# Forget and decay of the next head in steps between the chunks, and two stage openings reordered

**Profile.** The page is one execution under the profiler, slowest core; times in us unless marked ns, Lnnn a source line. Parts: engine busy times, 40 slices in busy tenths (PEclk is TensorE's granted clock), DMA queues, the critical chain, the costliest instruction groups (busy, mean ns, idle before and its releaser), DMA issues. The chain is left out here.

```text
span 2730.8 us, 44109 instructions
## 1 busy us (share of the span) xinstructions
PE 2399.2 (88%) x17523; PEld 1991.4 (73%) x17523; DVE 1264.2 (46%) x2229; ACT 1037.9 (38%) x1472; POOL 699.9 (26%) x529
## 2 busy tenths in 40 slices
PE   8989799987996995888869999998989969999980
PEld 7967456667994884877758999997557747777770
DVE  1033356645524753643333221211455148888866
ACT  1000167664214333455441221210112247777754
POOL 2231045533323221643411122220004401011003
PEclk9989779998997997999979899999998989999995
DMA  4353710003100003100021131112121069999976
GB/s 136 92 159 118 159 68 2 1 4 116 46 25 6 2 2 130 63 25 32 9 97 62 43 128 46 46 46 86 47 93 72 1 253 370 392 394 394 402 292 256
DMA packets 86059, 321.80 MB, mean 118 GB/s; under 512 B 14638, under 2 KB 35774, under 8 KB 65974
## 3 DMA queue, kind: packets, MB, share of 16 engines
q1 hardware_dynamic: 64550, 265.94, 27.0%
q10 hardware_dynamic: 12752, 28.14, 3.1%
q0 software_dynamic: 8608, 25.65, 2.6%
HBM read 281.14 MB, written 42.74 MB: 119 GB/s over the span
## 5 line engine op out<-in xcount | busy, mean ns | idle before, releaser
L2990 DVE TENSOR_TENSOR ex_low<-ex_raw,ex_high 128x2048 fp32r<-128x2048 f32 x138 | 308.7, 2285 | 23.7 <-ACT ex_high L2986 23.1
L2986 ACT ACTIVATE ex_high<-ex_raw 128x2048 fp32r<-128x2048 f32 x138 | 256.3, 1910 | 23.3 <-ACT o L3180 15.4
L173 PE MATMUL ps<-hx_high,hx_w 128*128 128x344 f32 x576 | 190.1, 330 | 3.2 <-PEq L1757 3.2
L174 PE MATMUL ps<-hx_high,hx_w 128*128 128x344 f32 x576 | 187.7, 326 | 0.0
L175 PE MATMUL ps<-hx_low,hx_w 128*128 128x344 f32 x576 | 187.3, 325 | 0.0
L1036 POOL TENSOR_SCALAR np_z<-np_z,np_sm 128x640 f32<-128x640 f32 (+12 forms) x128 | 125.5, 1005 | 231.5 <-DVE np_sm L1002 231.5
L3001 PE MATMUL ps<-ex_high,ex_xh 128*128 128x512 f32 x368 | 150.4, 409 | 8.3 <-DVE ex_xl L3224 8.3
L3002 PE MATMUL ps<-ex_high,ex_xl 128*128 128x512 f32 x368 | 147.1, 400 | 0.0
L3003 PE MATMUL ps<-ex_low,ex_xh 128*128 128x512 f32 x368 | 147.0, 399 | 0.0
L173 PE MATMUL ps<-cv_high,dnp_w 128*128 128x344 f32 x384 | 123.6, 322 | 23.6 <-DVE cv_low L165 23.6
L3082 POOL DMA_INDIRECT o<-scratch_s_x,ex_row x23 | 41.0, 1782 | 387.5 <-DMA ex_row<-scratch_s_row 376.8
(11 more groups left out here) (593 smaller groups left out, 6068.9 us busy)
## 6 DMA issues: line engine op xcount, KB each, us to landing
ex_raw<-in_w_eg SPq DMA_DIRECT2D x46, 1024.0 KB, 7.1
ex_raw<-in_w_eu SPq DMA_DIRECT2D x46, 1024.0 KB, 9.3
ex_raw<-in_w_ed SPq DMA_DIRECT2D x46, 1024.0 KB, 9.7
hx_raw<-in_w_mb SPq DMA_DIRECT2D x16, 768.0 KB, 4.4
scratch_s_rows<-o ACTq DMA_DIRECT2D x23, 512.0 KB, 8.6
dnp_w<-in_w_dn SPq DMA_DIRECT2D x16, 512.0 KB, 3.4
hg_raw<-in_w_hg SPq DMA_DIRECT2D x16, 512.0 KB, 3.4
ns_pg<-in_cache ACTq DMA_DIRECT2D x32, 192.0 KB, 2.6
```

Source lines behind the costliest of these rows:

```text
L173: pe.matmul(out, w[:, 0, k, :], x.high[:, k, tokens], start=first, stop=False)
L174: pe.matmul(out, w[:, 1, k, :], x.high[:, k, tokens], start=False, stop=False)
L2986: act.activation(self.high[:, q], self.raw[:, q], ACT.Copy).then_inc(self.high_done[q], 1)
L2990: eng.tensor_tensor(self.low[:, q], self.raw[:, q], self.high[:, q], ALU.subtract).then_inc(self.low_done[q], 1)
```

**Timings so far.**

| | before |
|---|---|
| time, median of 3 runs | 2734.68 us (2732.07 to 2740.47) |
| the profiled execution: time, span | 2732.5 us, 2730.8 us |
| TensorE matmul busy | 2399.2 us (88%) |
| VectorE, ScalarE, GpSimd busy | 1264.2, 1037.9, 699.9 us |
| mean granted TensorE clock | 0.922 |
| delta rule's projection, from its first product to its last | 634.0 to 816.9 us |
| third branch, from its first transfer to its last chunk's state update | 1052.5 to about 1400 us |

**Task.**

```python
def _trunk_layer(x, ...):
    (nsa_q, nsa_kv, nsa_g, dn_qkv, dn_a, dn_b, dn_g,
     hg_q, hg_f, hg_i, hg_g, merge) = _split(x @ w_in, IN_SPLITS)
    ...
    o_b, conv_new, dn_new = _deltanet_mixer(dn_qkv, dn_a, dn_b, dn_g, ...)
    o_c, hg_new = _hgrn2_mixer(hg_q, hg_f, hg_i, hg_g, hg_state, lb, hg_norm_w)

def _hgrn2_mixer(q_raw, f_raw, i_raw, gate_raw, s0, lb, norm_w):
    f = lb + (1.0 - lb) * jax.nn.sigmoid(f_raw)
    logf, k = jnp.log(f), 1.0 - f
    o, s_new = _gla_scan(q, k, v, logf, s0)
    return _gated_rmsnorm(o, gate_raw, norm_w), s_new

def _gla_scan(q, k, v, logf, s0):          # per chunk, with the state S
    G = jnp.cumsum(fc, axis=-2)
    attn = jnp.einsum('bhtk,bhsk,bhtsk->bhts', qc, kc, dec)
    o = jnp.einsum('bhtk,bhkv->bhtv', qc * jnp.exp(G), S) + jnp.einsum('bhts,bhsv->bhtv', attn, vc)
    S = S * jnp.exp(G[:, :, -1])[..., None] + jnp.einsum('bhsk,bhsv->bhkv', kc * jnp.exp(G[:, :, -1:] - G), vc)
```

**Change tried.**

- Third branch, heads: `forget` (ScalarE) is cut into four steps and `decay` (VectorE) into three. For the next head they now run after chunks 0, 1, 2, 5 and after chunks 3, 4, 5 of the loop, not ahead of it.
- Third branch, opening: the token loads move to SyncE's queue, between the two first weight loads; the squares of the norm move from ScalarE to VectorE, ahead of the token splits; the four norm sums get banks of their own where they can; TensorE computes two thirds of tile 0 quarter by quarter between the sums.
- Delta rule's projection: weight 0, then the tokens, then weight 1 go out on SyncE's queue; tile 0 is computed quarter by quarter as the low parts come.

```diff
@@ project, SyncE
+            sp.dma_start(wb[:, 0], wt[0]).then_inc(w_here[0], 16)
+            if stage is not None:
+                x.load(sp, stage)
+            sp.dma_start(wb[:, 1], wt[1]).then_inc(w_here[1], 16)
             if decays:
                 decays.sync(sp)
-            with sp.Fori(0, ntiles // 2) as i:
+            with sp.Fori(1, ntiles // 2) as i:
@@ project, TensorE
-            if stage is not None:
-                x.wait(pe)
...
+                for q, ks in x.pieces():
+                    pe.wait_ge(x.s["low"], q + 1)
+                    for n in range(NW):
+                        for k in range(ks.start, ks.stop):
+                            mm = product(pe, ps[:, n, 0:W], w2[:, 0], x, k, third(n), k == 0, k == KT - 1)
+                mm.then_inc(z_ready, 1)
@@ hgrn2
-            DN = 2
+            DN = (0, 2, 4, 0)
...
+            FORGET, DECAY = (0, 1, 2, 5), (3, 4, 5)
...
                 sp.dma_start(raw[:, 0], dr["w_hg"][4 * F]).then_inc(s["raw0"], 16)
+                x.load(sp, stage)
                 sp.dma_start(raw[:, 1], dr["w_hg"][4 * Q]).then_inc(s["raw1"], 16)
@@ hgrn2, TensorE
+                def as_it_comes():
+                    pe.wait_ge(s["split"], 1)
+                    for q, ks in x.pieces():
+                        pe.wait_ge(x.s["low"], q + 1)
+                        for n in range(2):
+                            for k in range(ks.start, ks.stop):
+                                mm = product(pe, ps[:, PROJ + n, 0:W], w2[:, 0], x, k, third(n), k == 0, k == KT - 1)
+                            if ks.stop == KT:
+                                mm.then_inc(s["projected"], 1)
...
-                for t in range(2):
-                    for n in range(NW):
-                        whole(t, n)
+                sums(0)
+                sums(1)
+                as_it_comes()
+                sums(2)
+                sums(3)
+                whole(0, 2)
+                for n in range(NW):
+                    whole(1, n)
+                pe.wait_ge(s["dln"], H4)
@@ hgrn2, ScalarE
-                for d in range(H4):
-                    act.activation(rd[d], od[:, d, 0:TP], ACT.Square).then_inc(s["dsq"], 1)
                 x.take_high(act, stage)
...
+                logarithm(0)
+                logarithm(1)
+                copy(0, 0)
+                copy(0, 1)
+                logarithm(2)
+                logarithm(3)
...
                     if more:
                         copy(nxt + 2, 2)
-                        forget(h + 1)
                     for i in range(NBLK):
                         n = h * NBLK + i
                         act.wait_ge(s["ou"], n + 1)
                         act.activation(o[:, h, i * BLK:(i + 1) * BLK], ps[:, KTB + n % 2, 0:P], ACT.Copy).then_inc(s["oc"], 1)
                         if more and i < 6 and i % 2:
                             copy(nxt + 3, i // 2)
+                        if more and i in FORGET:
+                            forget(h + 1, FORGET.index(i))
@@ hgrn2, VectorE
+                for d in range(H4):
+                    dve.tensor_tensor(rd[d], od[:, d, 0:TP], od[:, d, 0:TP], ALU.mult).then_inc(s["dsq"], 1)
                 x.take_low(dve, stage)
...
-                    if h + 1 < H4:
-                        decay(h + 1)
                     for i in range(NBLK):
                         n = h * NBLK + i
                         dve.wait_ge(s["ou"], n + 1)
                         dve.scalar_tensor_tensor(S[:, h, :], S[:, h, :], eg[:, i:i + 1], ps[:, VT + n % 2, 0:P], ALU.mult, ALU.add).then_inc(s["Su"], 1)
+                        if h + 1 < H4 and i in DECAY:
+                            decay(h + 1, DECAY.index(i))
```

More of the change, by code:

```diff
@@ L224, in _, with whole @@
         def _(pe):
+            third = lambda n: slice(n * W, (n + 1) * W)
+            def whole(j):
+                for n in range(NW):
+                    for k in range(KT):
+                        mm = product(pe, ps[:, 3 * j + n, 0:W], w2[:, j], x, k, third(n), k == 0, k == KT - 1)
+                mm.then_inc(z_ready, 1)
             pe.sem_inc(z_ready, 2)
-            if stage is not None:
-                x.wait(pe)
             if opening:
                 opening.tensor(pe)
-            with pe.Fori(0, ntiles // 2) as i:
+            pe.wait_ge(w_split, 3)
+            pe.wait_ge(z_copied, 1)
+            if stage is None:
+                whole(0)
+            else:
+                for q, ks in x.pieces():
[3 more added lines that the diff above has]
+                            mm = product(pe, ps[:, n, 0:W], w2[:, 0], x, k, third(n), k == 0, k == KT - 1)
+                mm.then_inc(z_ready, 1)
+            pe.wait_ge(w_split, 4)
+            pe.wait_ge(z_copied, 2)
+            whole(1)
+            with pe.Fori(1, ntiles // 2) as i:
                 for j in range(2):
@@ L233, in _ @@
                     pe.wait_ge(z_copied, 2 * i + j + 1)
-                    for n in range(NW):
[L235 to L238, removed]
+                    whole(j)
         @block.scalar
@@ L246, in _ @@
             if stage is not None:
-                x.load(act, stage)
                 x.take_high(act, stage)
@@ L1997, in piece @@
                     for k in range(4 * part, 4 * part + 4):
-                        if u == 0 and k % 2 == 0:
-                            pe.wait_ge(x.s["low"], k // 2 + 1)
                         mm = product(pe, out, w2[:, t % 2], x, k, third(n), k == 0, k == KT - 1)
@@ L2002, in piece, with sums @@
                         mm.then_inc(s["projected"], 1)
+                def as_it_comes():
[7 more added lines that the diff above has]
+                                mm.then_inc(s["projected"], 1)
+                def sums(d):
+                    pe.wait_ge(s["dsq"], d + 1)
+                    if d == 3:
+                        pe.wait_ge(s["dln"], 1)
+                    for n in range(2):
+                        mm = pe.matmul(ps[:, DN[d] + n, :], c.ones[:], rd[d][:, n * 512:(n + 1) * 512], start=True, stop=True)
+                    mm.then_inc(s["dss"], 1)
                 def whole(t, n):
@@ L2063, in _ @@
                                 pe.wait_ge(s["Su"], NBLK * h)
-                            else:
-                                pe.wait_ge(s["dln"], H4)
                             pe.wait_ge(s["copied"], NW * (4 * h + 3))
@@ L2121, in copy, with forget @@
                                    scale=P ** -0.5 if kind == Q else 1.0).then_inc(s["copied"], 1)
-                def forget(h):
+                def forget(h, step):
                     k = z[:, h % 2, F]
[L2125 to L2134, removed]
+                    if step == 0:
+                        if h:
+                            act.wait_ge(s["G"], h)
+                        act.wait_ge(s["copied"], NW * (4 * h + 1))
+                        act.activation(lf[:], k, ACT.Abs).then_inc(s["alink"], 1)
+                    elif step == 1:
+                        act.wait_ge(s["alink"], 2 * h + 1)
+                        act.activation(lf[:], lf[:], ACT.Exp, scale=-1.0).then_inc(s["alink"], 1)
+                    elif step == 2:
+                        act.wait_ge(s["alink"], 2 * h + 2)
+                        act.activation(lf[:], lf[:], ACT.Ln, bias=c.ones[:, 0:1]).then_inc(s["l"], 1)
+                    else:
+                        act.wait_ge(s["a"], h + 1)
+                        act.activation(k, k, ACT.Sigmoid, scale=-1.0).then_inc(s["k"], 1)
                 def square(h):
@@ L2143, in inverse_root, with logarithm @@
                     act.activation(norm, norm, ACT.Exp, scale=-0.5).then_inc(s["r"], 1)
[L2145 to L2150, removed]
+                def logarithm(d):
+                    act.wait_ge(s["dss"], d + 1)
+                    act.activation(bank2(rd[d]), ps[:, DN[d]:DN[d] + 2, :], ACT.Ln, bias=c.eps[:], scale=1.0 / P).then_inc(s["dln"], 1)
+                x.take_high(act, stage)
+                logarithm(0)
[5 more added lines that the diff above has]
+                for d in range(H4):
+                    act.wait_ge(s["dln"], d + 1)
+                    act.activation(rd[d], rd[d], ACT.Exp, scale=-0.5).then_inc(s["dr"], 1)
+                copy(0, 2)
+                act.wait_ge(s["dnormed"], H4)
+                for step in range(4):
+                    forget(0, step)
+                for n in range(NW):
+                    copy(1, n)
                 act.wait_ge(s["spilled"], 16)
@@ L2197, in _, with decay @@
                 link = Link(dve, s["link"])
+                for d in range(H4):
+                    dve.tensor_tensor(rd[d], od[:, d, 0:TP], od[:, d, 0:TP], ALU.mult).then_inc(s["dsq"], 1)
                 x.take_low(dve, stage)
-                def decay(h):
+                def decay(h, step):
                     G = Gs[:, h % 2]
[L2202 to L2207, removed]
+                    if step == 0:
+                        dve.wait_ge(s["l"], h + 1)
```

(10 more changed lines are left out.)

**Outcome.** Run time went down by 0.65%.

The changed kernel takes 2714.72 us (median of 6 runs, 2709.30 to 2722.68), the kernel before 2732.45 us (6 runs, 2730.04 to 2740.47). The ratio is 0.9935, 95% interval 0.9922 to 0.9948: 17.7 us faster.

What follows compares the result with a forecast made beforehand. The prediction took TensorE, or the chain that feeds it, to set the end in the two changed stages. Its terms of 21, 9 and 3 us sum to 33 us saved, giving 2702 us, between 2692 and 2718 us.

Steps and rivals of the forecast that it cites:

- The opening: Third branch's opening: TensorE loses part of its 14.4 us wait between norm sums and logarithms; counted as 3 us.
- The wait of the chunk loops: Third branch's chunk loops: TensorE's 7.1 us wait for the state goes in each of three heads; counted as 21 us.
- The first tile by quarters: Delta rule's projection: three quarters of tile 0 hide in TensorE's 23.6 us wait before the first product; counted as 9 us.
- The rival: Third branch: steps delay chunks, late G and sigmoid hold back the next head; about 2756 us, chance of slower 0.04.

**Why the prediction was right in direction and nearly twice too large.**

The prediction was 2702 us, between 2692 and 2718, from three terms of 21, 9 and 3 us. The kernel came to 2714.72 us: faster, inside the range, with 17.7 us where 33 were summed. The main cause of the gain lies in the third branch, whose stage is 16.7 us shorter in the trace (348.5 to 331.8 us from its first transfer to its last state update). TensorE's three waits of 7.1 us for the state are gone, of which 9.3 us are left with the steps between the chunks alone (339.2 us). The chain from the norm to head 0 is shorter, which is worth 7.3 us with the new opening alone (341.2 us). The projection adds 4.0 us. So the three terms measured 9.3, 4.0 and 7.3 us, 20.6 together.

That the time fell into the range is partly luck. The opening brought 4.3 us more than its term; without these the time would be about 2719 us, just above the range.

- **The wait of the chunk loops (predicted 21 us, measured 9.3).** Right: TensorE's waits for the state are gone, and the steps fit between chunks; the loop's first seven updates follow each other by 2.54 to 2.62 us. Wrong: the expectation that G (the running sum that starts the next head's levels), coming some 7 us later, would not hold back the next head. It did not delay ScalarE's exponential, which had its own table load ahead of it, but it moved GpSimd's work into one burst that fell on VectorE. From the loop's last state update to the end of the next head's first two factors it takes 9.2 us for 5.24, in three heads 11.9 us of the 21.3 won. With the one weight split moved out of that place, the factors went from 1.47 and 2.83 us back to 0.69 and 0.68, the stage from 331.8 to 319.0 us, and the kernel from 2714.72 to 2707.81 us. That shows the collision as the cause of most of this term's shortfall: 2.94 us a head directly (8.8 of the 12.8 us), the rest behind it in the head's levels.
- About 1 us a head remains with the split moved (6.27 us for 5.24). The timeline has the late sigmoid and its table load (1.06 and 1.28 us) ahead of the last two output copies on ScalarE there, and the exponential starts 3.72 us after the loop's last update for 2.69. This was not tried by itself.
- **The first tile by quarters (predicted 9 us, measured 4.0).** Right: within the stage the first product starts 10.6 us earlier and tile 0 is done 10.5 us earlier. The step that failed is the tacit one that TensorE sets the projection's pace throughout. It did so only while it lagged. ScalarE's copy of tile 0 comes only 2.2 us earlier (34.7 us after the first transfer for 36.8), and from there the chain of ScalarE and VectorE (copy, convolution, activation, next copy) takes 11.5 to 12.3 us a tile where TensorE needs 11.3. With both copies of a pair put ahead of the activations, the last product came after 194.6 us in place of 200.1; the same edit in the kernel before left it at 204.5 against 204.1. So about 5.5 us of the lead were lost in that chain.
- Why the chain is that slow has two candidates that no run separates: the order of copies and activations, and GpSimd again. In 11 of 12 tiles the weight split falls on a product of 8 columns in VectorE's convolution (2.02 us for 0.23), in the kernel before in none. From the end of a copy to the activation of its tile it takes 8.5 to 9.9 us, in the kernel before 7.6 to 8.3. An estimate from these lengths: with those of the kernel before, a pair of tiles would take the chain some 21.6 us in place of 23.7, less than TensorE's 22.7, so the order alone might not have cost anything.
- **The opening (predicted 3 us, measured 7.3 with this part alone).** The mechanism was named but too small. In the kernel before, each norm sum waited for the logarithm of the sum before, in one pair of accumulator banks; the four logarithms began 18.9, 23.9, 28.7 and 31.9 us after the stage's first transfer, and in the changed kernel at 17.5, 18.6, 22.5 and 24.2. The chain to the forget gate, not TensorE, does hold head 0, as the prediction said, but the logarithms stand in that chain: the forget gate starts 37.0 us after the first transfer for 44.7, and head 0's first factors end after 61.2 us for 67.1. The parts of the opening (loads, squares, banks) were not run one by one.
- **The rival** (steps and late G cost more than the wait) was right in kind: the late work gave back over half of the 21.3 us, but not all of it.
- The profiled executions also differ outside the changed code: 2.2 us ahead of the projection, 3.1 us less between projection and third branch, 5.9 us more from the third branch's end on. Over the eight traces of this study the stretch between projection and third branch varied from 232.8 to 238.3 us and the experts' products from 419.9 to 431.2, with the same code. In the kernels with all three parts, the step of the samples behind the third branch is 2.5 to 2.9 us longer (134.4 us otherwise); why stays open. The times of the three parts run alone lie 9.0, 5.3 and 9.3 us below the kernel before, 23.6 together and more than the 17.7 of the whole change; with 95% intervals of some 4 to 6 us to either side of each, this is not clearly apart.

**What to carry to other kernels.**

When a piece of work is spread into the gaps of a loop, its result comes later: look at which engine waits for that result, what it then does in one burst, and on which engine's critical instructions that burst falls. Both terms that fell short here had GpSimd's weight split on top of a VectorE instruction that others waited for (2.83 us for 0.69, and 2.02 for 0.23). A head start given to the engine that sets the pace is kept only up to the slack of the chain behind it; the next wait to look for is the one that the lagging engine has been hiding.

**What the runs showed of the hardware.**

A VectorE instruction can be held up until a GpSimd instruction ends: a product of two tensors in SBUF (128x512) took 0.69 us alone and 2.83 us when GpSimd's subtraction of 2.67 us (1170.71 to 1173.38 us) ran over it; it ended at 1173.93, about its own length after GpSimd's end. The product before it took 1.47 us beside the cast, and ended 0.56 us after the cast's end. The Trainium skill says on its page "SBUF — State Buffer", section "Who interferes with whom", that a VectorE instruction with two SBUF inputs contends with a GpSimd instruction that reads SBUF, and that this is an exclusive lock. This case's trace agrees, with the 2.83 us for 0.69.

Executions of the same code were granted different clocks: in the unchanged start of the delta rule, over 39 us, TensorE's mean was 0.60 of full speed in the kernel before and 0.74 in the changed one (columns: stretch, its length, busy time and count of TensorE's products and weight loads, VectorE, ScalarE and GpSimd, granted clock, DMA share, GB/s):

```profile
837.00:876.00 39.00, 21.54 (x77) 16.08 (x78) 20.34 (x44) 17.24 (x26) 1.31 (x2) 0.60 0.03 9
```

```profile
831.00:870.00 39.00, 20.94 (x108) 15.97 (x108) 22.00 (x49) 18.55 (x30) 3.32 (x4) 0.74 0.03 9
```

Both stretches mix the two levels, 2.4 GHz and half of it. The changed kernel got more done in its stretch (108 matmuls for 77), but its diff did not make this gain: the kernel before with only ScalarE's order in the projection turned also had 0.74 there. Over the eight traces the whole stretch from the projection to the third branch took 232.8 us at a mean clock of 0.91 and 238.3 us at 0.87, the shortest and the longest. What decides the clock there stays open.
